# Turning rows by TensorE and VectorE instead of by DMA transposes in a hybrid decoder step

## The edit

Groups 1 to 3 of the mixer's rows are turned by TensorE (xt_next, 8 transposes of 128x128 a tile, 12 tiles) and evicted by VectorE with the norm weight (hT_ev), as in group 0. Keys and output rows of groups 1 and 2 take the path of groups 0 and 3. For the MLP, ScalarE writes the rows with their columns in another order, a row tile is loaded back from h2d, VectorE transposes it in 32x32 blocks, the blocks go to a new DRAM tensor h2t, and four DMAs a group bring them in, one for each 32 partitions. The tile h2 then lies as [partition, block, k, 32], so the moving operand of the up matmul is 16 pieces of 32 elements. The diff, cut to its core:

```diff
-        h2 = view(o_h[0], 4096, BF16).rearrange("p (k n) -> p k n", k=8)
-        h23 = hT[1]
+        h2 = [view(o_h[i], 17 * 256, BF16).rearrange("p (a k n) -> p a k n", a=17, k=8) for i in range(2)]
+        hrow = [[view(o_h[i] + 2048 * j, 1024, BF16) for j in range(2)] for i in range(2)]
+        hblk = [[view(o_h[i] + 4096 + 2048 * j, 1024, BF16) for j in range(2)] for i in range(2)]
...
+            def xt_next(g, t):
+                b, free = banks.one(("xt", g, t), S["hT"], xi(g, t))
+                for f in free:
+                    h.wait_ge(*f)
+                h.wait_ge(S["xn"], xni(g, t))
+                o = ps[:, b, :].bitcast(BF16).rearrange("p (k n) -> p k n", k=8)
+                for k in range(8):
+                    i = h.transpose(out=o[:, k, :], in_=xn[t % 2][:, k * 128:(k + 1) * 128], identity=ident_b)
+                i.then_inc(S["x_tr"], 1)
...
-                    if g in (1, 2):
-                        h.wait_ge(Sob[0], bdi(4 * g + 2))
-                        h.wait_ge(Sob[1], bdi(4 * g + 1))
...
-                if not by_dma(k):
-                    h.wait_ge(S["ktT"], kti(k) - 1)
-                    for n in range(4):
-                        i = h.transpose(out=psT[:, n, :], in_=kt[:, n, c:c + 128], identity=ident_b)
-                    i.then_inc(S["kt_tr"], 1)
+                h.wait_ge(S["ktT"], kti(k) - 1)
+                for n in range(4):
+                    i = h.transpose(out=psT[:, n, :], in_=kt[:, n, c:c + 128], identity=ident_b)
...
-                if by_dma(k):
-                    h.wait_ge(S["kA_in"], 64 * g)
-                else:
-                    h.wait_ge(S["ktT"], kti(k))
...
-                if g in (0, 3):
-                    r_p(4 * g)
+                r_p(4 * g)
...
                 ya_unit(g, 4)
+                if g < 3:
+                    xt_next(g + 1, 0)
                 ga_unit(g, 6)
...
                 ya_unit(g, 6)
+                if g < 3:
+                    xt_next(g + 1, 1)
...
                 yb_unit(g, 0)
+                if g < 3:
+                    xt_next(g + 1, 2)
...
                 yb_unit(g, 4)
+                if g < 3:
+                    xt_next(g + 1, 3)
...
-                    i = h.matmul(ps[:, b, :], lhsT=W[:, k, c:c + 128], rhs=h23[:, k, 0:512] if g == 3 else h2[:, k, :], start=(k == 0), stop=(k == 7))
+                    i = h.matmul(ps[:, b, :], lhsT=W[:, k, c:c + 128], rhs=h2[hT_of(g)][:, 0:16, k, :], start=(k == 0), stop=(k == 7))
...
-                h.activation(out=xn[t % 2][0:rows, :], in_=src[0:rows, :], func=AF.Copy).then_inc(S["h2c"], 1)
+                out = xn[t % 2][0:rows, :].rearrange("p (r k j) -> p k r j", r=4, k=8)
+                h.activation(out=out, in_=src[0:rows, :].rearrange("p (k r j) -> p k r j", k=8, r=4), func=AF.Copy).then_inc(S["h2c"], 1)
...
-            def hT_scale(g, ks):
-
+            def h2_turn(g, t):
+                rows = 128 if t < 4 else 32
+                i = t % 2
+                h.wait_ge(Shr[i], hri(g, t))
+                if t >= 2:
+                    h.wait_ge(Shb[i], hri(g, t - 2))
+                h.transpose(out=hblk[stage_of(g)][i][0:rows, :], in_=hrow[stage_of(g)][i][0:rows, :]).then_inc(S["hB"], 1)
+            def h2_scale(g, ks=range(8)):
                 if ks[0] == 0:
-                    for i in range(2):
-                        h.wait_ge(Sxt[i], xti(g, 2 + i))
+                    h.wait_ge(Sh2l[g], 64)
+                H = h2[hT_of(g)][:, 0:17 if g == 3 else 16]
                 for k in ks:
-                    i = h.tensor_scalar(out=hT[g % 2][:, k, 0:512], in0=hT[g % 2][:, k, 0:512], scalar1=gmix[:, k:k + 1], scalar2=None, op0=ALU.mult)
+                    i = h.tensor_scalar(out=H[:, :, k, :], in0=H[:, :, k, :], scalar1=gmlp[:, k:k + 1], scalar2=None, op0=ALU.mult)
                 if ks[-1] == 7:
-                    i.then_inc(S["hTs"], 1)
-
-            def h2_scale(g):
-                h.wait_ge(Sh2l[g], 16)
-                H, n = (h23, 528) if g == 3 else (h2, 512)
-                for k in range(8):
-                    i = h.tensor_scalar(out=H[:, k, 0:n], in0=H[:, k, 0:n], scalar1=gmlp[:, k:k + 1], scalar2=None, op0=ALU.mult)
-                i.then_inc(S["h2g"], 1)
+                    i.then_inc(S["h2g"], 1)
...
                 norm1(k + 3)
+                if g < 3:
+                    hT_ev(g + 1, 0)
                 ya_ev(g, 5)
                 norm2(k + 3)
                 ya_ev(g, 6)
+                if g < 3:
+                    hT_ev(g + 1, 1)
                 if g == 3:
                     h.wait_ge(S["Tst"], 17)
...
-                    n = m - (5 if g == 0 else 3)
-                    if g < 3 and n in (0, 1):
-                        hT_scale(g + 1, range(4 * n, 4 * n + 4))
+                    if g < 3 and m in (0, 4):
+                        hT_ev(g + 1, 2 + m // 4)
+                    if g == 3 and 1 < m < 6:
+                        h2_scale(0, range(2 * m - 4, 2 * m - 2))
...
+                    if g in (1, 2) and f in (19, 21, 23, 25):
+                        h2_turn(g + 1, (f - 19) // 2)
+                    if g == 2 and f == 27:
+                        h2_turn(3, 4)
+                if g == 0:
+                    for t in range(4):
+                        h2_turn(1, t)
...
-            def turn_x(g, t):
-
-                if t == 0:
-                    if g == 1:
-                        h.wait_ge(S["pool_mm"], 2)
-                        h.wait_ge(S["fold_mm"], 8)
-                    else:
-                        h.wait_ge(S["gb_mm"], gi(g - 2, 7))
-                h.wait_ge(S["xn"], xni(g, t))
-                h.dma_start_transpose(out=hT[g % 2][:, :, 128 * t:128 * t + 128], in_=xn[t % 2]).then_inc(Sxt[t % 2], 16)
-
-            def turn_keys(g):
-
-                h.wait_ge(S["kt"], ci(g, 3))
-                for n in range(4):
-                    h.dma_start_transpose(out=ktA[:, n], in_=kt[:, n, 32:544]).then_inc(S["kA_in"], 16)
-
-            def turn_ob(k):
-                if k % 4 == 0:
-                    h.wait_ge(S["pooled"], ci(k // 4, 3))
-                h.wait_ge(S["ob"], obi(k))
-                h.dma_start_transpose(out=obT[:, :, 128 * (k % 4):128 * (k % 4) + 128], in_=ob[k % 2]).then_inc(Sob[k % 2], 16)
...
+            def load_rows(g, t):
+                rows, r0 = (128, (4 * g + t) * 128) if t < 4 else (16, 2048)
+                i = t % 2
+                if t == 0:
+                    h.wait_ge(Sh2[0], h2i(g, 4 if g == 3 else 2))
+                    h.wait_ge(Sh2[1], h2i(g, 3))
+                if g == 0 and t == 0:
+                    h.wait_ge(S["gb_mm"], 24)
+                elif g == 1 and t == 0:
+                    h.wait_ge(S["gb_mm"], 32)
+                if t >= 2:
+                    h.wait_ge(S["hB"], hbi(g, t - 2))
+                elif g > 1:
+                    h.wait_ge(S["hB"], hbi(g - 1, t + 2))
+                h.dma_start(out=hrow[stage_of(g)][i][0:rows, :], in_=h2d[r0:r0 + rows, :]).then_inc(Shr[i], 16)
+            def store_blocks(g, t):
+                rows, r0 = (128, (4 * g + t) * 128) if t < 4 else (32, 2048)
+                i = t % 2
+                h.wait_ge(S["hB"], hbi(g, t))
+                h.dma_start(out=h2t[r0:r0 + rows, :], in_=hblk[stage_of(g)][i][0:rows, :]).then_inc(Shb[i], 16)
             def load_h2(g):
 
-                if g == 0:
-                    h.wait_ge(S["gb_mm"], 24)
-                elif g == 3:
-                    h.wait_ge(S["gb_mm"], 32)
-                    h.wait_ge(Sh2[0], h2i(3, 4))
-                else:
+                for i in range(2):
+                    h.wait_ge(Shb[i], hri(g, 4 - i if g == 3 else 2 + i))
+                if g in (1, 2):
                     h.wait_ge(S["up_mm"], 32 * g)
-                if g < 3:
-                    h.wait_ge(Sh2[0], h2i(g, 2))
-                h.wait_ge(Sh2[1], h2i(g, 3))
+                n = 17 if g == 3 else 16
+                src = h2t[512 * g:512 * g + 32 * n, :].rearrange("(a j) (r n) -> r j a n", a=n, r=4)
+                for r in range(4):
+                    h.dma_start(out=h2[hT_of(g)][lane(r), 0:n].rearrange("p a k n -> p a (k n)"), in_=src[r]).then_inc(Sh2l[g], 16)
+            def turn_h2(g):
+                load_rows(g, 0)
+                load_rows(g, 1)
+                store_blocks(g, 0)
+                load_rows(g, 2)
+                store_blocks(g, 1)
+                load_rows(g, 3)
+                store_blocks(g, 2)
                 if g == 3:
-                    h.dma_start_transpose(out=h23, in_=h2d[1536:2064, :]).then_inc(Sh2l[3], 16)
-                else:
-                    h.dma_start_transpose(out=h2, in_=h2d[512 * g:512 * g + 512, :]).then_inc(Sh2l[g], 16)
+                    load_rows(3, 4)
+                store_blocks(g, 3)
+                if g == 3:
+                    store_blocks(3, 4)
...
             for t in range(4):
-                turn_x(1, t)
-                if t > 0:
```

(105 more changed lines are left out.)

## What the kernel has to compute

```python
h = _rmsnorm(x, g_mix);  z = h @ w_in                    # 1024 -> 4608
u, q, f, v, og, ga, gb = split(z)
ya = (pooled(u) @ w_pool * pool_scale) @ w_a             # branch A
o  = hgrn(silu(q), f, v)                                 # branch B: recurrence, 4 heads of 128
yb = (_rmsnorm(o, g_onorm) * silu(og)) @ w_b
x  = x + (sigmoid(ga) * ya + sigmoid(gb) * yb) @ w_out
x  = x + square(relu(_rmsnorm(x, g_mlp) @ w_up)) @ w_down   # 1024 -> 4096 -> 1024
y  = _rmsnorm(x, g_final)
```

## Where the time went without the edit

| | |
|---|---|
| time, median of 3 runs | 899.26 us |
| span of the profiled execution, slowest core | 900.3 us |
| spans of the 8 cores | 893.2 to 900.3 us |
| TensorE (PE) busy | 856.2 us, 95% |
| VectorE (DVE) busy | 419.5 us, 47% |
| ScalarE (ACT) busy | 328.6 us, 36% |
| GpSimd (POOL) busy | 210.7 us, 23% |
| PE's share of the chain that ended last | 85% |
| DMA transposes, SBUF to SBUF | 26, median 3.9 us to landing |
| DMA transposes from h2d | 4, median 11.5 us to landing |

### One profiled run, no edit

The page is one execution under the profiler, slowest core; times in us unless marked ns, Lnnn a source line. Parts: engine busy times, 40 slices in busy tenths (PEclk is TensorE's granted clock), DMA queues, the critical chain, the costliest instruction groups (busy, mean ns, idle before and its releaser), DMA issues.

```text
span 900.3 us, 14430 instructions; the slowest of 8 cores (893.2 to 900.3 us)
## 1 busy us (share of the span) xinstructions
PE 856.2 (95%) x4724; PEld 421.4 (47%) x4810; DVE 419.5 (47%) x703; ACT 328.6 (36%) x585; POOL 210.7 (23%) x285
## 2 busy tenths in 40 slices
PE   3987989999999999999999999999999999999997
PEld 2655644444444444454444444444444444444444
DVE  4775437585667658673554213442134321334232
ACT  3565426363545535442143302333023321233311
POOL 5163230654244541734300100001000010000200
PEclk9998999999999999999999999999999999999999
DMA  8999924546273734997799812102123001300011
GB/s 177 171 174 208 192 85 165 139 98 169 92 199 88 158 102 158 194 181 130 147 204 206 136 71 80 38 1 60 61 86 80 1 24 47 117 1 1 9 42 47
DMA packets 84692, 97.74 MB, mean 109 GB/s; under 512 B 39677, under 2 KB 56701, under 8 KB 84604
## 3 DMA queue, kind: packets, MB, share of 16 engines
q1 hardware_dynamic: 68988, 65.84, 26.0%
q0 software_dynamic: 15280, 30.41, 22.5%
q10 hardware_dynamic: 352, 0.56, 0.3%
HBM read 92.34 MB, written 26.11 MB: 132 GB/s over the span
## 4 chain that ended last, share of the span: by engine, by line
PE 85%; DMA 8%; DVE 2%; issue 2%; POOL 2%; ACT 0%; POOLq 0%; SPq 0%; DVEq 0%; another core or an unknown queue 0%; ACTq 0%
PE ps L865 24%; PE ps L927 23%; PE ps L420 14%; PE ps L557 6%; DMA arena<-w_in 5%; PE ps L478 5%; PE ps L501 3%; DMA arena<-xp 2%; PE ps L917 2%; PE ps L516 2%; PE ps L417 2%; PE ps L418 1%; DMA arena<-sth 1%; DVE arena L1394 1%; DVE arena L1532 1%
## 5 line engine op out<-in xcount | busy, mean ns | idle before, releaser
L865 PE MATMUL ps<-arena 128*128 128x512 bf16 x1003 | 220.7, 379 | 1.2 <-issue 0.2
L927 PE MATMUL ps<-arena 128*128 128x512 bf16 x940 | 207.0, 379 | 1.9 <-DMA arena<-w_down 0.7
L420 PE MATMUL ps<-arena 128*128 128x512 bf16 x658 | 154.6, 382 | 6.0 <-DVE arena L1532 3.0
L865 PEld LDWEIGHTS ps<-arena 128*128 128x128 bf16 x1024 | 100.0, 98 | 121.0 <-issue 0.9
L927 PEld LDWEIGHTS ps<-arena 128*128 128x128 bf16 x960 | 93.8, 98 | 114.5 <-issue 1.6
L1777 DVE TENSOR_TENSOR arena<-arena 128x512 bf16<-128x512 f32 x128 | 88.4, 692 | 120.2 <-ACT arena L1308 120.1
L1308 ACT ACTIVATE arena<-ps 128x512 f32<-128x512 f32 x128 | 76.4, 597 | 143.8 <-PE ps L865 137.0
L1903 POOL TENSOR_SCALAR arena<-arena 128x1 f32<-128x1 f32 (+2 forms) x67 | 15.2, 227 | 446.5 <-ACT arena L1321 405.7
L1321 ACT ACTIVATE arena<-arena 128x1024 bf16<-128x1024 f32 (+3 forms) x35 | 36.1, 1031 | 193.1 <-DVE arena L1804 172.9
L420 PEld LDWEIGHTS ps<-arena 128*128 128x128 bf16 x672 | 64.9, 98 | 82.8 <-issue 9.0
L1804 DVE SCALAR_TENSOR_TENSOR arena<-ps,arena 128x1024 f32<-128x1024 f32 x15 | 19.3, 1284 | 116.4 <-PE ps L927 116.3
(11 more groups left out here) (174 smaller groups left out, 865.3 us busy)
## 6 DMA issues: line engine op xcount, KB each, us to landing
arena<-xp SPq DMA_DIRECT2D x32, 512.0 KB, 5.0
arena<-w_in POOLq DMA_DIRECT2D x8, 1024.0 KB, 27.6
x1d<-arena SPq DMA_DIRECT2D x16, 512.0 KB, 4.1
arena<-w_up POOLq DMA_DIRECT2D x8, 1024.0 KB, 16.0
arena<-x1d SPq DMA_DIRECT2D x16, 512.0 KB, 4.7
y_p<-arena SPq DMA_DIRECT2D x15, 512.0 KB, 2.9
h2d<-arena SPq DMA_DIRECT2D x16, 256.0 KB, 2.7
arena<-sth SPq DMA_DIRECT2D x16, 256.0 KB, 4.1
```

The lines of the kernel that those rows point to most:

```text
L420: i = h.matmul(ps[:, b, :], lhsT=w, rhs=H[:, k, 0:512], start=(k == 0), stop=(k == 7))
L865: i = h.matmul(ps[:, b, :], lhsT=W[:, k, c:c + 128], rhs=h23[:, k, 0:512] if g == 3 else h2[:, k, :], start=(k == 0), stop=(k == 7))
L927: i = h.matmul(ps[0:rows, b + half, :], lhsT=aT[:, f, 128 * t:128 * t + rows], rhs=wdn[f][:, half * 512:(half + 1) * 512], start=(f == 0), ...
```

## Measured

Slower: a run takes 1.6% more time than it did.

The changed kernel takes 913.56 us (median) beside 899.34 us for the kernel before: a ratio of 1.016, with a 95% interval of 1.0144 to 1.0176, so 1.6% slower, some 14 us. One of its four runs took 1027.82 us in a slower state of the chip, with one die at a clock of 0.85 to 0.87, and is left out of the ratio. In its profiled execution the cores span 903.7 to 911.8 us (mean 907.9; before 893.2 to 900.3, mean 896.2), so every core is later, not one.

What follows compares the result with a forecast made beforehand. The prediction took TensorE as the bound in mixer and MLP: 8.4 to 12 us of added transposes less 2.5 us given back, some 6 to 9.5, taken as 7 us, giving 906.5 us, between 900.5 and 914.

Steps and rivals of the forecast that it cites:

- what was priced at 6 to 9.5 us: Mixer on TensorE: 152 added transposes, 8.4 to 12 us, all on the path, less 2.5 us of waits given back.
- what was priced at nothing: MLP rows' way through DRAM and VectorE's block transposes: hidden behind the group's down matmuls and in VectorE's room, no cost counted.
- The transposes' price: Mixer on TensorE: 152 more 128x128 transposes at 0.055 us each, 8.4 us, all on the path.
- The upper end of the sum: Mixer on TensorE: the 152 transposes cost up to about 12 us with a switch for each of the 26 groups.
- What the change gives back: TensorE in the mixer: the 2.3 us wait for scaling hT and part of 3.0 us for yb's eviction, taken as 2.5 us.
- The dearer way: Outside the sum, unsized: up matmuls' operand in pieces of 32 might stream slower; new PSUM banks might make TensorE wait for VectorE.

## Review

### Why the prediction had the direction and not the size

The forecast was slower, from 899 to 906.5 us in a range of 900.5 to 914, with all of the loss in the mixer's new transposes on TensorE; the time is 913.56 us. The direction holds, the size is half of the measured one, and the larger part of the loss is not where it was put. That the time still lies in the range is luck: what was priced at 6 to 9.5 us cost some 3, and what was priced at nothing cost some 11.

**Main cause.** In group 3 of the mixer VectorE now turns the rows of MLP group 0 and scales them there, and both wait for transfers through DRAM while VectorE's list holds operations that TensorE needs next. On the slowest core the third block transpose waits 6.67 us for its row tile; the four operations that make the recurrence's queries stand behind it; TensorE waits 4.82 us for them, and its granted clock is 0.55 in the 6.2 us that follow. Later the scaling waits 5.8 us for the blocks, ahead of evictions that TensorE waits for. With the block transposes and the scaling later in VectorE's list, and nothing else changed, the ratio to the kernel before falls from 1.016 to 1.0035 (1.0024 to 1.0047): some 11 of the 14 us are these waits and the lower clock behind them. With only one of the two late it is 1.0097 (transposes late) or 1.0129 (scaling late).

**The step that failed** was the one that gave the MLP's new way no cost: "The MLP's way through DRAM is long, but it has the whole group's down matmuls to hide in, and VectorE's room takes the block transposes; I count nothing for it." For MLP groups 1 to 3 that is true within 0.5 us: the steps from one down projection to the next are 111.5, 110.5 and 114.6 us after and 111.0, 110.5 and 114.6 before. For group 0 there are no down matmuls ahead of it; its turn lies in the mixer, and there the term put at nothing measured 11 us. And room on an engine is a sum over a stretch, while its list is in order: VectorE had been 35 of 50 us busy there before, and what hurt was not the 1.25 us of a block transpose but the 6.67 us that it stood waiting.

**Why the wait is long.** The row tiles' buffers are two, so the third load waits for the first turn, and it then shares the DMA engines with the loads of w_up. With the first two of these held back until the turns were done, a row load landed in 2.7 us instead of 7.7 and a block store in 2.1 instead of 8.9. That kernel was not faster (ratio 1.0168): the weights that were moved back then held the down projection, 6.7 us on one core.

**The transposes' price** was right. It was read as 0.055 us each from the starts of matmuls. (The upper end of the sum, 12 us with a switch for each of 26 groups, does not come out of its rows: 0.47 us for four with their switch, less 0.22, is 0.25 us a switch, some 15 us in all; nothing near it was measured.) Eight transposes of a tile after the change, in TensorE's timeline:

```profile
199.67 0.61 PE L418 MATMUL ps<-arena 128*128 128x128 bf16 x8
200.12 1.89 PE L436 MATMUL ps<-arena 128*128 128x512 bf16 x8
```

0.45 us from start to start, 0.056 us each. Each of the two middle steps has 60 of them, 3.4 us at that price, yet these steps grew by only 1.9 and 2.1 us on one chip; the next paragraph has most of the rest.

**What the change gives back** was put too low, at 2.5 us. The wait of 2.3 us for the scaling of hT is gone. The 3.0 us of waits for the evictions of yb, of which "part" was counted, were one of 1.5 us in each middle step and fell to 0.4 us each. They came from the same scaling, which stood ahead of an eviction in VectorE's list. VectorE before, timeline of the first of the two:

```profile
225.47 2.86 DVE L1394 TENSOR_SCALAR arena<-arena 128x512 bf16<-128x512 bf16 x4
228.25 0.68 DVE L1532 TENSOR_TENSOR arena<-ps,arena 128x512 f32<-128x512 f32 x1
```

After the change one eviction with the norm weight, 1.21 us, has this place. So the waits give back 4.5 us in all, and the scaling was as much a part of the DMA path's price as its landing. And on four of eight cores in each of two traces of the kernel before, the granted clock fell to its lower level about where the 2.3 us wait lies (0.97 on average from 100 to 150 us on the slowest core); after the change it is 1.00 there on all eight. So the first step, from the start to the first output projection, is 2.0 us shorter although 32 transposes were added to it (its spread over the cores, 130 to 136 us before, is as large, so that size is uncertain; on one chip it is 131.0 us before and 128.8 and 129.2 us in two kernels with the mixer's part as changed). The sum for the mixer and what stays of the MLP's way is 3.2 us (with the block transposes and the scaling both late: 899.6 beside 896.38 us), not 6 to 9.5.

**The dearer way** that was named outside the sum did not come: the moving operand in pieces of 32 streams as fast as before, 379 ns a matmul and 55.3 us for 32 up units and their start in both kernels. That new PSUM banks would make TensorE wait for VectorE did not show either: its waits for evictions fell.

**Not settled.** With the mixer's part alone and the MLP's rows by DMA transposes, the time was 907.5 us, 899.21 to 910.56 us over five runs, though seven of eight cores of the profiled run ended by 896.6 us. There TensorE stood still for 4.46 us on one core, to 388.14 us, in the middle of a group of matmuls, without a releaser in the profile, while the DMA engines were busy throughout. Late code for the engine is likely: of the 16 KB packets that the profile counts as instructions (queue q8), one on this core ran from 380.8 to 386.6 us, 5.8 us, while the longest other one in the 64 core traces of this case took 2.9 us, and these traces hold no other stop of TensorE over 1 us without a releaser. It is one stop and one packet, and no run varied it, so it is not shown.

### What to carry to other kernels

When work moves to an engine that has room, look not at its busy share but at what stands behind the new operation in its list: an operation that waits for a transfer makes everything behind it wait as well. Put it where its data have long landed, or where no other engine needs what follows; here that reordering alone took back 11 of 14 us. And read a transfer's landing time in the stretch where it will run: the same store of 256 KB took 2.1 or 8.9 us, depending on the weight loads beside it.

### What was not expected of the hardware

- An idle time of 4.8 us of TensorE was followed by 6.2 us at a granted clock of 0.55, in which 16 matmuls took 6.37 us instead of 3.62: the stall cost 1.6 times its length.
- Matmuls whose moving operand is 16 pieces of 32 bf16 elements, 512 bytes apart, took 379 ns, as with 512 in a row.
- The block transpose of a 128x1024 bf16 tile took 1.23 to 1.25 us on VectorE.
